# Output products of two branches: seven quarter products in place of eight, with sums of operands formed ahead

## The edit

The operand `u` of each output product is cut into four quarters: two halves of its eight feature blocks, two halves of the 1,056 tokens. For a pair of output blocks, seven products of sums of quarters (a scheme of Strassen's kind, in Winograd's form) take the place of eight quarter products, each of 4 feature blocks x 2 token tiles of 264 x 3 matmuls. The two token tiles of a product alternate within each feature block. The sums of weights are formed on VectorE for every pair. The seven operands ("parts") of each branch are summed and split during the gate products: those of the recurrence are stored to memory and read back later, two of those of the retention too. The two merge stages become two stages of gate products alone (`gates`), whose results go to memory, and one stage (`mixed`) with all output products: pairs 0 to 3 for the retention, pairs 4 to 7 for the recurrence, the second set added in memory by GpSimd's transfers. In the gate stages, weights are now split by ScalarE and VectorE. The removed function `merge`, the new helper `lru_parts` and lines that only pass names along are cut from the diff.

```diff
+def gates(nc, keep, A, R, J, tag, col, dst, at, following, before=None):
...
+        for i in range(len(products) - (1 if following else 0)):
+            load(i + 4)
+            if i in gate_of:
+                j = gate_of[i]
+                sp.wait_ge(sig_done, j * CT + CT)
+                sp.dma_start(dst[j], sg[j % 2][:]).then_inc(stored[j % 2], 16)
+                p.between(sp, j)
...
+    def scalar(act):
+        if before:
+            before.after_first_gate(act)
+        for i in range(KD + (1 if following else 0)):
+            if i + 2 < len(products):
+                J.split_hi(act, *products[i + 2][0])
+            if i in gate_of:
+                j = gate_of[i]
+                s, turn = at[j]
+                for c in range(CT):
+                    J.tile_taken(act, s, turn, c)
+                    cols = slice(c * CW, (c + 1) * CW)
+                    act.activation(sg[j % 2][:, cols], sg[j % 2][:, cols], ACT.Sigmoid).then_inc(sig_done, 1)
+                p.between(act, j)
...
+    def vector(dve):
+        for i in range(KD + (1 if following else 0)):
+            if i in gate_of and not (before and i == 0):
+                gate_input(dve, gate_of[i])
+            if i not in gate_of:
+                p.first_values(dve)
+            if i + 2 < len(products):
+                J.split_lo(dve, *products[i + 2][0])
+            if i in gate_of:
+                p.between(dve, gate_of[i])
...
+def mixed(nc, keep, A, R, M, turns, heads, last_gates, parts_lru, raws_lru, parts_ret, gates_lru, gates_ret, merged):
...
+    def load_part(sp, i):
+        region_free(sp, 1, i)
+        sp.dma_start(area[i].bitcast(F32), parts_lru[i]).then_inc(part_in[i], 16)
+    def load_w(sp, p):
+        q = p % 2
+        if p >= 2:
+            sp.wait_ge(lo_done, 4 * (p - 2) + 4)
+        w, b = blocks(p)
+        for m, dst in enumerate((w_a[q], w_b[q])):
+            sp.dma_start(dst[:] if m == 0 else dst, w[:, (b + m) * P:(b + m + 1) * P].rearrange("(k p) n -> p k n", p=P)).then_inc(w_in[q], 16)
     def sync(sp):
...
+        def load_sg(o):
+            if o >= RING:
+                sp.wait_ge(gated, o - RING + 1)
+            p, b, cols = place(o)
+            sp.dma_start(sg[o % RING], (gates_ret if p < SECOND else gates_lru)[b][:, cols]).then_inc(sg_in[o % RING], 16)
+        last_gates.evicted(sp, KD - 1)
+        last_gates.stored(sp)
+        for o in range(RING):
+            load_sg(o)
...
+            for i in range(8):
+                o = 8 * p + i
+                if i == 4 and p + 2 < PAIRS:
+                    load_w(sp, p + 2)
+                if p == SECOND - 1:
+                    if i == 1:
+                        load_part(sp, 0)
+                    if i in (2, 4, 6):
+                        load_part(sp, i // 2)
+                if p == SECOND and i == 0:
+                    load_part(sp, 4)
+                if o + RING < 8 * PAIRS:
+                    load_sg(o + RING)
+                if p < SECOND:
+                    sp.wait_ge(gated, o + 1)
+                    _, b, cols = place(o)
+                    sp.dma_start(merged[b][:, cols], tile[o % RING]).then_inc(stored[o % RING], 16)
...
     def gpsimd(pool):
+        for o in range(KEPT, 8 * PAIRS):
+            _, b, cols = place(o)
+            pool.wait_ge(gated, o + 1)
+            pool.dma_start(merged[b][:, cols], tile[o % RING], accum_op=ALU.add).then_inc(put[o % RING], 16)
...
+    def lru_hi(act, i):
+        if i == 5:
+            act.wait_ge(raws_in, 16)
+        region_free(act, 1, i)
+        part_hi_of(act, i, i, raws[i - 5])
...
+    def weights_hi(act, p, i):
+        n = 4 * p + i
+        if n == 0:
+            last_gates.product_over(act, KD - 2)
+        elif n == 1:
+            last_gates.product_over(act, KD - 1)
+        else:
+            before = (n - 2) % 4
+            act.wait_ge((y_done, z_done, y_done, z_done)[before][1], (n - 2) // 4 * 2 + (1, 1, 2, 2)[before])
+        if i == 0:
+            act.wait_ge(w_in[p % 2], 32 * (p // 2) + 32)
+        elif i == 3:
+            act.wait_ge(s4_done, p + 1)
+        else:
+            act.wait_ge(summed, 3 * p + 3)
...
+    def weights_sums(dve, p):
+        a, b = w_a[p % 2], w_b[p % 2]
+        dve.wait_ge(w_in[p % 2], 32 * (p // 2) + 32)
+        dve.tensor_tensor(w_sum[:, HK:KD, :], b[:, 0:HK, :], b[:, HK:KD, :], ALU.add).then_inc(summed, 1)
+        dve.tensor_tensor(b[:, 0:HK, :], a[:, 0:HK, :], b[:, 0:HK, :], ALU.subtract).then_inc(summed, 1)
+        dve.wait_ge(summed, 3 * p + 1)
+        dve.tensor_tensor(w_sum[:, 0:HK, :], w_sum[:, HK:KD, :], a[:, 0:HK, :], ALU.subtract).then_inc(summed, 1)
+    def weights_fourth(dve, p):
+        a = w_a[p % 2]
+        dve.wait_ge(summed, 3 * p + 3)
+        dve.wait_ge(lo_done, 4 * p + 1)
+        dve.tensor_tensor(a[:, HK:KD, :], a[:, HK:KD, :], w_sum[:, 0:HK, :], ALU.subtract).then_inc(s4_done, 1)
...
+    def during_gates(eng, j):
+        if eng is nc.sync:
+            if j in (4, 5):
+                eng.wait_ge(part_lo_done, LO_RET[j + 1])
+                eng.dma_start(parts_ret[j - 4], area[2].bitcast(F32)).then_inc(parts_stored, 16)
+            if j == 6:
+                eng.wait_ge(diff_kept, 1)
+                for q in range(2):
+                    eng.wait_ge(M.split_done[q], turns)
+                    load_w(eng, q)
+            if j == 7:
+                last_gates.product_over(eng, KD - 1)
+                for m in range(2):
+                    eng.dma_start(area[5 + m].bitcast(F32), parts_ret[m]).then_inc(part_in[m], 16)
+        elif eng is nc.scalar:
+            if j == 2:
+                heads.over(eng)
+                part_hi_of(eng, 0, 0, q11)
+                part_hi_of(eng, 1, 1, q21)
+            if j == 3:
+                eng.wait_ge(turned, 4)
+                part_hi_of(eng, 5, 2, q21)
+            if j == 4:
+                eng.wait_ge(parts_stored, 16)
+                part_hi_of(eng, 6, 2, q22)
+            if j == 5:
+                eng.wait_ge(parts_stored, 32)
+                part_hi_of(eng, 2, 2, q11)
+                eng.wait_ge(part_lo_done, LO_RET[2])
+                eng.activation(q11, diff, ACT.Copy).then_inc(diff_kept, 1)
+            if j == 6:
+                weights_hi(eng, 0, 0)
+            if j == 7:
+                weights_hi(eng, 0, 1)
+                last_gates.product_over(eng, KD - 1)
+                part_hi_of(eng, 3, 3, q12)
+        elif eng is nc.vector:
+            if j == 2:
+                heads.over(eng)
+                eng.tensor_tensor(diff, q22, q12, ALU.subtract).then_inc(turned, 1)
+                part_lo_of(eng, 1, 0, q11)
+                eng.wait_ge(turned, 1)
+                eng.tensor_tensor(q11, diff, q11, ALU.add).then_inc(turned, 1)
+                part_lo_of(eng, 2, 1, q21)
+            if j == 3:
+                eng.wait_ge(turned, 2)
+                eng.tensor_tensor(q12, q22, q11, ALU.subtract).then_inc(turned, 1)
+                eng.tensor_tensor(q21, q21, q11, ALU.subtract).then_inc(turned, 1)
+                part_lo_of(eng, 3, 2, q21)
+            if j == 4:
+                part_lo_of(eng, 4, 2, q22)
+            if j == 5:
+                part_lo_of(eng, 5, 2, q11)
+            if j == 6:
+                weights_sums(eng, 0)
+                weights_lo(eng, 0, 0)
+                weights_fourth(eng, 0)
+            if j == 7:
+                weights_lo(eng, 0, 1)
+                part_lo_of(eng, 6, 3, q12)
...
+        def product(p, bank, part, batch, slot, first, done, bank_free):
+            n = 4 * p + batch
+            cols = [slice(g * GT, g * GT + GT) for g in range(2)]
+            out = [bank[g][:, 0:GT] for g in range(2)]
+            for k in range(HK):
+                w = HK * slot + k
+                for g in range(2):
+                    if k == 0:
+                        bank_free(g)
+                    pe.matmul(out[g], M.w_hi[n % 2][:, w, :], part_hi[part][:, k, cols[g]], start=(first and k == 0), stop=False,
+                              skip_group_check=True)
+                    pe.matmul(out[g], M.w_hi[n % 2][:, w, :], part_lo[part][:, k, cols[g]], start=False, stop=False,
+                              skip_group_check=True)
+                for g in range(2):
+                    mm = pe.matmul(out[g], M.w_lo[n % 2][:, w, :], part_hi[part][:, k, cols[g]], start=False, stop=(k == HK - 1),
+                                   skip_group_check=True)
+                    if k == HK - 1:
+                        mm.then_inc(done[g], 1)
...
+        for p in range(PAIRS):
+            batch_ready(p, 0)
+            part_ready(p, 0)
+            if p == 0:
+                last_gates.evicted(pe, KD - 2)
+            product(p, X, 0, 0, 0, True, x_done, lambda g: pe.wait_ge(copied[g], 3 * p) if p else None)
+            part_ready(p, 1)
+            if p == 0:
+                last_gates.evicted(pe, KD - 1)
```

(272 more changed lines are left out.)

144 lines of the change are left out of this document (112 added, 32 removed).

## What the kernel has to compute

```python
    y_lru = (jax.nn.gelu(lg.astype(f32)) * hs).astype(dt) @ w_lru_o
    ...
    y_ret = (jax.nn.silu(rg.astype(f32)) * o).astype(dt) @ w_ret_o

    merged = jax.nn.sigmoid(ga.astype(f32)) * y_lru.astype(f32) + jax.nn.sigmoid(gb.astype(f32)) * y_ret.astype(f32)
    out = merged.astype(dt) @ w_out
```

## The kernel as it stood

| what | value |
| --- | --- |
| median of 3 runs | 1832.96 us |
| the profiled execution's own time | 1831.3 us (its span; one core) |
| TensorE busy | 1771.6 us, 97% |
| VectorE, ScalarE, GpSimd busy | 1124.6, 809.0, 307.9 us |
| mean granted TensorE clock | 0.982 |
| read from and written to memory | 288.18 MB, 36.47 MB |

### One profiled run, no edit

One profiled execution on the slowest core, in us unless ns is written; L12 is line 12 of the kernel. 1 busy time (PEld: TensorE's weight loads), 2 busy tenths in 40 slices (PEclk: granted clock), 3 DMA queues, 4 the chain that ended last, 5 costly groups with the idle time before them and its releaser, 6 DMA issues. The chain is left out here.

```text
span 1831.3 us, 25733 instructions
## 1 busy us (share of the span) xinstructions
PE 1771.6 (97%) x10069; PEld 1545.6 (84%) x10069; DVE 1124.6 (61%) x1453; ACT 809.0 (44%) x900; POOL 307.9 (17%) x190
## 2 busy tenths in 40 slices
PE   8999999999999999999999979989999999999993
PEld 7999989999999999999999968847777777777772
DVE  8777661113566555554732243457888888899886
ACT  6456550001222222232300022227878887787875
POOL 0000022221000000000133310022332322343231
PEclk8999999999999999999999989989999999999997
DMA  4111112223111111111122456558999999999994
GB/s 158 32 47 52 52 35 70 70 71 117 49 38 34 37 37 49 37 34 37 50 94 94 166 175 225 199 207 326 369 388 378 384 381 378 383 386 394 383 341 153
DMA packets 146659, 316.54 MB, mean 173 GB/s; under 512 B 11170, under 2 KB 106626, under 8 KB 121865
## 3 DMA queue, kind: packets, MB, share of 16 engines
q1 hardware_dynamic: 136040, 287.81, 42.5%
q0 software_dynamic: 10528, 27.48, 5.5%
HBM read 288.18 MB, written 36.47 MB: 177 GB/s over the span
## 5 line engine op out<-in xcount | busy, mean ns | idle before, releaser
L243 PE MATMUL job_ps<-xn_hi,w_hi 128*128 128x352 f32 x1488 | 495.4, 333 | 2.0 <-issue 2.0
L245 PE MATMUL job_ps<-xn_hi,w_lo 128*128 128x352 f32 x1488 | 479.1, 322 | 0.0
L244 PE MATMUL job_ps<-xn_lo,w_hi 128*128 128x352 f32 x1488 | 478.3, 321 | 0.0
L243 PEld LDWEIGHTS job_ps<-xn_hi,w_hi 128*128 128x128 f32 x1488 | 280.4, 188 | 5.8 <-issue 2.7
L244 PEld LDWEIGHTS job_ps<-xn_lo,w_hi 128*128 128x128 f32 x1488 | 281.1, 189 | 2.5 <-issue 0.3
L245 PEld LDWEIGHTS job_ps<-xn_hi,w_lo 128*128 128x128 f32 x1488 | 280.0, 188 | 0.0
L2485 DVE TENSOR_TENSOR ex_raw_lo<-ex_raw,ex_w_hi 128x2048 fp32r<-128x2048 f32 x88 | 200.0, 2284 | 11.2 <-ACT ex_w_hi L2350 11.1
L212 POOL CAST w_hi<-w_raw 128x1024 fp32r<-128x1024 f32 x30 | 34.3, 1143 | 942.1 <-PE job_ps L245 721.9
L2350 ACT ACTIVATE ex_w_hi<-ex_raw 128x2048 fp32r<-128x2048 f32 x88 | 168.7, 1917 | 52.0 <-PE ex_y L2219 23.9
L797 ACT ACTIVATE gate<-gate 128x352 f32<-128x352 f32 x48 | 22.5, 497 | 258.8 <-DVE gate L820 258.8
L2485 DVE TENSOR_TENSOR u_lo<-u,ex_w_hi 128x2048 fp32r<-128x2048 f32 x52 | 118.3, 2286 | 13.8 <-ACT ex_w_hi L2350 11.7
(11 more groups left out here) (333 smaller groups left out, 3405.3 us busy)
## 6 DMA issues: line engine op xcount, KB each, us to landing
ex_raw<-in_w_chunks SPq DMA_DIRECT2D x88, 1024.0 KB, 9.9
u<-in_w_chunks SPq DMA_DIRECT2D x52, 1024.0 KB, 8.8
raw_more<-in_w_chunks SPq DMA_DIRECT2D x52, 1024.0 KB, 9.1
w_raw<-in_w_in SPq DMA_DIRECT2D x64, 512.0 KB, 4.1
merged_lru<-gate SPq DMA_DIRECT2D x8, 528.0 KB, 4.6
spare<-merged_lru SPq DMA_DIRECT2D x8, 528.0 KB, 5.3
merged<-gate SPq DMA_DIRECT2D x8, 528.0 KB, 4.7
w_raw<-in_w_lru_o SPq DMA_DIRECT2D x8, 512.0 KB, 3.7
```

Source lines behind the costliest of these rows:

```text
L243: pe.matmul(out, M.w_hi[s][:, k, :], x_hi[:, k, cols], start=(k == 0), stop=False)
L244: pe.matmul(out, M.w_hi[s][:, k, :], x_lo[:, k, cols], start=False, stop=False)
L245: mm = pe.matmul(out, M.w_lo[s][:, k, :], x_hi[:, k, cols], start=False, stop=(k == KD - 1))
```

## Forecast, written ahead of the run

TensorE was taken to bound both changed stages; -20 (matmuls) + 12 (entry) + 11 (switch) + 5 (store, clock) = +8 us, giving 1841 us, range 1820 to 1862.

## On the chip

The edit cost 1.7% of the run time.

The kernel takes 1862.16 us after the change, the median of four runs (1861.15 to 1866.86), against 1833.01 us before: a ratio of 1.0168, 95% interval 1.0153 to 1.0182, or 29 us slower. The profiled execution is the longest of the four, 1866.86 us, with a span of 1865.2 us, so the trace shows 33.9 us of difference where the medians show 29.

The account below looks back on a forecast made before the run.

Parts of the forecast that it names:

- Matmul time: Output products: 1,152 matmuls taking 183 us give way to 1,344 of 264 columns at 0.121 us, 163 us: 20 us less.
- Steady pairs: Output pairs away from entry and switch: room for all operand preparation, about 2.0 us ScalarE and 2.35 us VectorE per quarter.
- The entry: Start of output products: two stores gate ScalarE, then weights, then gate tiles behind 4.3 MB operand loads; 12 us idle TensorE.
- The switch: Change from retention to the other branch: 10.8 MB, some 32 us of transfer, last two operands split late; 11 us.
- Slower clock behind gaps and the added store at the end: After gaps and at the output stage's end: slower clock (0.80 with the old gap) and added store cost 5 us.
- The way to a faster kernel: Transfers interleave, entry chain hides behind gate products: only some 9 us of waits, about 1822 us; chance of faster 0.29.

## Afterwards

### Why the prediction had the direction and missed the size

The forecast was 1841 us, slower by 8; the kernel takes 1862.16 us, slower by 29, just over the end of the range at 1862. **The main cause of the outcome is that operands reach TensorE late at two places of the new output stage**: at its entry, where it follows the gate products, and at the switch from the retention's operands to the recurrence's. With the stores and reloads of two operands at the entry, and the reload and late split of the second branch's operands at the switch, both left out, the kernel took 1816.98 us: 45 us less than the changed kernel, and 15 us less than the kernel before. (It multiplies other data in their place, so this is the price of the two places.) The direction and both places were forecast; three of the four terms of the sum were too small, that of the switch by the most among the waits, and the late requests there were not foreseen.

- *Matmul time: 20 us less were forecast.* Right but for 2 us. A matmul of 264 columns takes 0.1225 us against an estimate of 0.121 us, and the products need 165 us against 183 us before: 18 us less.
- *Steady pairs, it was said, have room for the preparation.* Right. In a stretch of 40 us in the middle, 945 to 985 us, TensorE is busy for all of it, and of all pairs outside the two places one shows a wait, of 1.0 us.
- *The entry: 12 us of waits, from two stores that hold ScalarE and gate tiles queued behind two operand loads.* The chain was the forecast one, but the term was mis-sized: the waits are 8.3 and 7.8 us, 16.1 together, and without the stores and reloads of these two operands the kernel was 17.5 us faster. The first wait hangs on the two stores, for each of which ScalarE stood still over 7 us. The second was shown by order alone: with the small gate tiles asked for ahead of the 4.3 MB, and nothing left out, the kernel took 1857.04 us, 5.1 us less.
- *The switch: 11 us of waits, because 32 us of transfer come in little more than a pair's time and two operands are split late.* This step failed most among the waits: they are 20.1 us, and leaving out the reload and split made the kernel 25.6 us faster. The forecast set the transfer against a pair's time; but SyncE asks for each operand only after it has waited for the tile ahead of it in its program, 14 to 17 us after the operand's place is free for the third to fifth, and the operands share the queue with weights and tiles. 14.13 MB moved in 40 us, TensorE waited 2.6 to 7.1 us for each of these three, and the split, 4.9 us, came on top. No run tells the late requests and the full queue apart.
- *Slower clock behind gaps and the added store at the end: 5 us.* This failed too. The lower clock behind the gaps costs 11 us within the stage: the stage takes 213.4 us, of which 165 are matmuls at the full clock and 37.2 are waits. Ahead of the projection 2.7 us came on top, about 14 us in all. The clock was charged for one old gap; here gaps stand in a row at both places, and in 985 to 1032 us its mean is 0.82.
- *The way to a faster kernel: transfers interleave and the chain at the entry hides behind the gate products, 1822 us.* It did not happen. The tile asked for behind 4.3 MB was waited for until 12 us after its request.

On that last point, the Trainium skill's page "DMA: Bandwidth & Descriptors" states in "Queues, rings and completion order" that each DMA engine consumes the descriptors of one issuer's ring in ring order. The run that asked for the small tiles first agrees with it, by its 5.1 us. The same page, in "Where 436 GB/s comes from", gives a limit of about 358 GB/s of memory traffic for a core. The trace of the changed kernel differs, and decides here: its expert stage moves 382 GB/s from 1306 to 1772 us. So the 353 GB/s of the 40 us at the switch are not shown to be a ceiling.

### What to carry to other kernels

When a scheme saves matmuls in exchange for prepared operands, first list each place where the set of operands changes, and for each one write down when SyncE can ask for it, given what it waits for ahead of that request, and when it lands behind everything else in the same queue. Here the matmuls kept their 18 us, and two such places took 36 us of waits, plus 11 us of slow clock behind the gaps. A gap in front of TensorE is to be charged with more than its own length, and small transfers that an in-order engine waits for belong ahead of the large ones (5.1 us here).

### What the runs showed of the hardware that was not expected

After the wait of 8.3 us at the entry the matmuls of 264 columns started 0.22 us apart, at the level of 1.2 GHz, where they start 0.1225 us apart at 2.4 GHz. The timeline of TensorE in the changed kernel:

```profile
897.15 0.42 PE L1141 MATMUL job_ps<-mx_parts_early,w_hi 128*128 128x264 f32 x1
897.37 0.42 PE L1143 MATMUL job_ps<-mx_parts_early,w_hi 128*128 128x264 f32 x1
```

Four waits of 2.6 to 7.1 us, with some 3 to 5 us of matmuls ahead of each, left the mean clock of 985 to 1032 us at 0.82, while the kernel without the late operands shows 1.00 in the same stretch. The block behind the mixed stage also began late. The last two stores that add in memory, requested by GpSimd at 1102.9 and 1103.7 us with 132 KB each, landed 3.2 and 3.6 us later, and the next block began at 1108.9 us, 6.0 us after the first request. The plain store of the kernel before, requested at 1073.5 us with 528 KB, landed 2.6 us later, and the block began at 1076.6 us, 3.1 us after the request. Of the 2.9 us between the two, about 1 us is the slower landing, 0.8 us the second request behind the first, and 1.1 us a longer way from the landing to the start, for which no run shows a cause.
